# Two neighbouring ring slots filled by one DMA in a decoder layer on eight cores

**Profiler page.** The page is one execution under the profiler, slowest core; times in us unless marked ns, Lnnn a source line. Parts: engine busy times, 40 slices in busy tenths (PEclk is TensorE's granted clock), DMA queues, the critical chain, the costliest instruction groups (busy, mean ns, idle before and its releaser), DMA issues.

```text
span 737.6 us, 6110 instructions; the slowest of 8 cores (728.8 to 737.6 us)
## 1 busy us (share of the span) xinstructions
PE 466.1 (63%) x2429; PEld 219.0 (30%) x2429; DVE 346.5 (47%) x541; ACT 96.7 (13%) x228; POOL 95.5 (13%) x119
## 2 busy tenths in 40 slices
PE   0519449978967675655457586546585776556765
PEld 0417337756522221222015211101142223213211
DVE  0765467365553360842614630202976653253354
ACT  2100010101200000001112100101021232212222
POOL 1000000000000000000000000000034454343310
PEclk9858859987997897888558787768687898888976
DMA  8999999999999999999999999999999999999991
GB/s 269 338 336 338 340 333 346 341 342 345 339 347 339 339 346 338 338 341 342 344 344 336 324 319 343 330 341 332 342 334 323 344 338 333 330 325 330 341 320 76
DMA packets 25674, 242.35 MB, mean 329 GB/s; under 512 B 5467, under 2 KB 6235, under 8 KB 6363
## 3 DMA queue, kind: packets, MB, share of 16 engines
q0 software_dynamic: 16560, 144.29, 56.7%
q1 hardware_dynamic: 8496, 97.22, 40.0%
q10 hardware_dynamic: 590, 0.45, 0.2%
HBM read 260.59 MB, written 0.26 MB: 354 GB/s over the span
## 4 chain that ended last, share of the span: by engine, by line
DMA 70%; PE 16%; DVE 9%; issue 2%; another core or an unknown queue 2%; ACT 2%; POOL 0%; DVEq 0%; POOLq 0%
DMA ring<-w_ada 19%; DMA wring<-w_p 17%; DMA v_rows<-v_experts,idx_v 9%; DMA wring<-w_pq 6%; DMA wring<-w_out 6%; DMA wring<-w_uk 5%; DMA u_rows<-u_experts,idx_m 4%; DMA wring<-w_gate 3%; DVE acc L1028 2%; PE ps L489 2%; DVE u_rows L1308 2%; PE ps L476 2%; PE ps L650 2%; PE ps L838 1%
## 5 line engine op out<-in xcount | busy, mean ns | idle before, releaser
L1028 DVE SCALAR_TENSOR_TENSOR acc<-ring,small,acc 128x1024 f32<-128x1024 f32 (+1 forms) x105 | 182.8, 1741 | 96.8 <-DMA ring<-w_ada 93.7
L489 PE MATMUL ps<-wring,hT 128*128 128x512 f32 x128 | 78.0, 766 | 52.8 <-DMA wring<-w_p 52.0
L1308 DVE SCALAR_TENSOR_TENSOR u_rows<-u_rows,ps 128x1024 f32<-128x1024 f32 x64 | 75.1, 1218 | 36.9 <-PE ps L766 21.4
L389 POOL DMA_DIRECT2D ring<-w_ada x40 | 21.3, 535 | 344.5 <-DVE acc L1028 343.7
L476 PE MATMUL ps<-hT,wring 128*128 128x256 f32 x256 | 60.5, 390 | 0.0
L489 PEld LDWEIGHTS ps<-wring,hT 128*128 128x128 f32 x128 | 30.0, 246 | 100.6 <-DMA wring<-w_p 63.2
L838 PE MATMUL ps<-v_rows,mixw 128*32 128x512 f32 x256 | 40.7, 705 | 26.6 <-DMA v_rows<-v_experts,idx_v 24.0
L395 POOL DMA_INDIRECT u_rows<-u_experts,idx x32 | 31.7, 992 | 186.5 <-DVE idx_v L1234 133.1
L476 PEld LDWEIGHTS ps<-hT,wring 128*128 128x128 f32 x256 | 48.1, 193 | 13.0 <-issue 7.0
L766 PE MATMUL ps<-hbw,sel 96*128 96x512 bf16 x128 | 41.1, 435 | 8.7 <-DVE u_rows L1308 7.4
L471 PE MATMUL ps<-hT,wring 128*128 128x256 f32 x128 | 35.9, 430 | 16.9 <-ACT hT L872 16.9
(11 more groups left out here) (291 smaller groups left out, 437.4 us busy)
## 6 DMA issues: line engine op xcount, KB each, us to landing
ring<-w_ada POOLq DMA_DIRECT2D x40, 2048.0 KB, 32.9
wring<-w_p SPq DMA_DIRECT2D x16, 1408.0 KB, 30.5
wring<-w_out SPq DMA_DIRECT2D x8, 2048.0 KB, 21.3
wring<-w_pq SPq DMA_DIRECT2D x8, 2048.0 KB, 21.5
wring<-w_gate SPq DMA_DIRECT2D x7, 2048.0 KB, 23.6
wring<-w_p SPq DMA_DIRECT2D x8, 1600.0 KB, 26.4
wring<-w_uq SPq DMA_DIRECT2D x3, 1536.0 KB, 36.6
hT<-x_all SPq DMA_DIRECT2D x1, 2048.0 KB, 13.5
```

The source lines that it names most:

```text
L389: pool.dma_start(ring[:, n % RING, :], src).then_inc(ada_full[n % RING], 16)
L489: mm(ps[:, n, :], hT[:, k, t * P:(t + 1) * P], w_tile(m)[:, c * 512:(c + 1) * 512], start=k == 0, stop=k == KD - 1)
L1028: ins = stt(a, src, cs[:, k:k + 1], a, ALU.mult, ALU.add)
L1308: stt(half, half, 1.0, flat(ps[:, 1 + 2 * hf:3 + 2 * hf, :]), ALU.mult, ALU.mult, accum_out=dots[:, i, hf:hf + 1]).then_inc(u_dot, 1)
```

**Timings so far.**

| What | Before |
|---|---|
| time, median of 3 runs | 744.26 us (742.9 to 744.94) |
| profiled execution: span of the slowest core | 737.6 us |
| PE busy, DVE busy | 466.1 us, 346.5 us |
| DMA packets, bytes | 25674, 242.35 MB |
| DMA, mean rate | 329 GB/s |
| share of the chain of waits | DMA 70%, PE 16%, DVE 9% |

**Task.**

```python
mod = (cs @ w_ada[l] + b_ada[l]).reshape(B, 6, 1, D_MODEL)
...
h = rmsnorm(x, g_pre_mix[l]) * (1.0 + scale1) + shift1
proj = h @ w_in[l]
q_lat, kv_lat, k_rope, mq, mk, mv = jnp.split(proj, offsets, axis=-1)
o_mla = mla_group(q_lat, kv_lat, k_rope, g_q_lat[l], w_uq[l], g_kv_lat[l], w_ukv[l])
o_moba = moba_group(mq, mk, mv)
o = jnp.concatenate([rmsnorm(o_mla, g_out_mla[l]), rmsnorm(o_moba, g_out_moba[l])], axis=-1)
x = x + gate1 * rmsnorm(o @ w_out[l], g_post_mix[l])
h2 = rmsnorm(x, g_pre_ffn[l]) * (1.0 + scale2) + shift2
y2 = peer(h2, w_peer_q[l], sub_keys_1[l], sub_keys_2[l], u_experts[l], v_experts[l])
x = x + gate2 * rmsnorm(y2, g_post_ffn[l])
```

**Change tried.** The tiles of each ring are taken in twos. One DMA fills two neighbouring slots, with one row a partition that holds both tiles' rows (a last tile without a partner goes alone); the weights are laid out for it in HBM ahead of the launch, one tensor a pair. A ring then has two semaphores, one a pair of slots; a pair's DMA waits until both tiles that had its slots before have been used, and a reader of either tile waits for the whole pair. Tiles, their order and their readers stay. The second tile of a pair begins right behind the first, wherever that ends.

```diff
--- before.py
+++ after.py
@@ -91,6 +91,9 @@
     FIRST[_name] = len(TILES)
     TILES += [(_name, _i, _width) for _i in range(_count)]
     END[_name] = len(TILES)
+
+
+PAIRS = [sum(w for _, _, w in TILES[m:m + 2]) for m in range(0, len(TILES), 2)]
 
 
 
@@ -305,8 +308,8 @@
 
         ld_vec, ld_x, ld_cst, ld_turn, ld_wide, st_out = map(sem, ("ld_vec", "ld_x", "ld_cst", "ld_turn", "ld_wide", "st_out"))
         own_in, own_mm, own_ev = map(sem, ("own_in", "own_mm", "own_ev"))
-        w_full = [sem(f"w_full{q}") for q in range(WRING)]
-        ada_full = [sem(f"ada_full{q}") for q in range(RING)]
+        w_full = [sem(f"w_full{q}") for q in range(WRING // 2)]
+        ada_full = [sem(f"ada_full{q}") for q in range(RING // 2)]
         u_full = [sem(f"u_full{q}") for q in range(ROWS)]
         v_full = [sem(f"v_full{q}") for q in range(ROWS)]
         w_used, ada_used, ones_ok, c_exp, c_ok = map(sem, ("w_used", "ada_used", "ones_ok", "c_exp", "c_ok"))
@@ -344,7 +347,9 @@
             return oh[:, t // OH, :, t % OH]
 
         def w_tile(m):
-            return wring[:, m % WRING, :]
+
+            pair, at_ = m // 2 % (WRING // 2), m % 2 * TILES[m // 2 * 2][2]
+            return wring[:, 2 * pair:2 * pair + 2, :].rearrange("p s c -> p (s c)")[:, at_:at_ + TILES[m][2]]
 
         turn = cst[0:ROPE, C_COS:C_COS + 4 * T].rearrange("p (f s t) -> p f s t", f=2, s=2)
 
@@ -369,11 +374,12 @@
             sp.dma_start(flat(hT[:, :, :]), args["x_all"]).then_inc(ld_x, 16)
             sp.dma_start(cst[:, 0:C_LOADED], args["cst"]).then_inc(ld_cst, 16)
             sp.dma_start(turn[:, :, 1, :], args["turn"]).then_inc(ld_turn, 16)
-            for m, (name, i, width) in enumerate(TILES):
-                if m >= WRING:
-                    sp.wait_ge(w_used, m - WRING + 1)
-                i += G2_RING if name == "gate2" else 0
-                sp.dma_start(w_tile(m)[:, 0:width], args[f"w_{name}"][i]).then_inc(w_full[m % WRING], 16)
+            for j in range(len(PAIRS)):
+                if 2 * j >= WRING:
+                    sp.wait_ge(w_used, 2 * j - WRING + 2)
+                pair = j % (WRING // 2)
+                dst = wring[:, 2 * pair:2 * pair + 2, :].rearrange("p s c -> p (s c)")[:, 0:PAIRS[j]]
+                sp.dma_start(dst, args[f"w{j}"]).then_inc(w_full[pair], 16)
             for b in range(2):
                 half = slice(b * (CB // 2), (b + 1) * (CB // 2))
                 sp.wait_ge(f_out, b + 1)
@@ -382,11 +388,14 @@
 
         @block.gpsimd
         def _(pool):
-            for n in range(ADA_TILES + G2_RING):
-                if n >= RING:
-                    pool.wait_ge(ada_used, ada_done(n - RING))
-                src = args["w_ada"][n] if n < ADA_TILES else args["w_gate2"][n - ADA_TILES]
-                pool.dma_start(ring[:, n % RING, :], src).then_inc(ada_full[n % RING], 16)
+            for j in range(ADA_TILES // 2):
+                if 2 * j >= RING:
+                    pool.wait_ge(ada_used, ada_done(2 * j - RING + 1))
+                pair = j % (RING // 2)
+                pool.dma_start(flat(ring[:, 2 * pair:2 * pair + 2, :]), args["w_ada"][j]).then_inc(ada_full[pair], 16)
+            pool.wait_ge(ada_used, ada_done(ADA_TILES - RING + 1))
+            pair = ADA_TILES // 2 % (RING // 2)
+            pool.dma_start(ring[:, 2 * pair, :], args["w_ada_rest"]).then_inc(ada_full[pair], 16)
 
             def gather(table, n, own, multi, row, full):
 
@@ -434,7 +443,7 @@
             mm = nc.tensor.matmul
 
             def w_wait(m):
-                pe.wait_ge(w_full[m % WRING], 16 * (m // WRING + 1))
+                pe.wait_ge(w_full[m // 2 % (WRING // 2)], 16 * (m // WRING + 1))
 
             def mod_sum(g):
 
@@ -712,7 +721,7 @@
                 for i in range(lo, hi):
                     n, m = ADA_TILES + i, FIRST["gate2"] + i - G2_RING
                     if i < G2_RING:
-                        pe.wait_ge(ada_full[n % RING], 16 * (n // RING + 1))
+                        pe.wait_ge(ada_full[n // 2 % (RING // 2)], 16 * (n // RING + 1))
                         w = ring[:, n % RING, :]
                     else:
                         w_wait(m)
@@ -1015,7 +1024,7 @@
 
                 for n in range(lo, hi):
                     g, i, per_tile, cols = ada_group(n)
-                    dve.wait_ge(ada_full[n % RING], 16 * (n // RING + 1))
+                    dve.wait_ge(ada_full[n // 2 % (RING // 2)], 16 * (n // RING + 1))
                     if i == 0 and g >= 2:
                         dve.wait_ge(mod_mm, g - 1)
                     for kk in range(per_tile):
@@ -1410,6 +1419,12 @@
         "u_experts": np.ascontiguousarray(a["u_experts"][0]),
         "v_experts": np.ascontiguousarray(a["v_experts"][0]),
     }
+    streams = {name: shared.pop(f"w_{name}") for name, _, _ in STREAM}
+    shared["w_ada"] = np.ascontiguousarray(shared["w_ada"].reshape(-1, 2, P, SLOT).transpose(0, 2, 1, 3).reshape(-1, P, 2 * SLOT))
+    shared["w_ada_rest"] = streams["gate2"][0]
+    for j in range(len(PAIRS)):
+        shared[f"w{j}"] = np.concatenate([streams[name][i + (G2_RING if name == "gate2" else 0)]
+                                          for name, i, _ in TILES[2 * j:2 * j + 2]], 1)
     maps = []
     for core in range(CORES):
         maps.append({**shared, "cst": tables(core), "turn": turns(core),
```

**After the run.** New time over old: 1.0306, so slower.

The kernel after takes 767.54 us (median of 4 runs, 765.67 to 769.48) against 744.31 us before (4 runs): 1.0306 times as long, 95% interval 1.0265 to 1.0347, or 23.2 us more. The profiled execution's span is 766.5 us on its slowest core, core 1 (before: 737.6 us). The two spans lie 28.9 us apart and the times 23.2 us, since the profiled execution of the kernel before was some 5 us quicker than its own kernel's other runs (an estimate: in the profiled execution of the kernel after the time is 1.8 us above the span).

A forecast was written before the change was run, and what follows sets the result against it. The prediction took the kernel to be bound by its DMA transfers, with bytes unchanged. It summed 3 us at the norms and 1 us elsewhere, less 2 us of seams, to +2 us on 744.3: 746 us, range 736 to 756.

The forecast's parts named there:

- the late refill: Both rings: a pair refilled only when both halves are used, leaving 4.19 MB, 12.5 us, in flight; before three tiles, 18.7 us.
- The direction, slower: Whole kernel: chance of slower 0.43, same 0.27, faster 0.30.
- the kernel is bound by its transfers: From 20 to 720 us: DMA engines busy 0.93 to 1.04 of every stretch, PE and DVE waiting for tiles.
- longer rows are not cheaper: Weight queues: 8.7 KB packets at 21.6 GB/s per engine, 11.4 KB at 20.6; rival: 1.5% faster weight stages, 737 us; faster 0.30.
- The first term: Norms between w_out and w_pq: pair held 13.9 us, engines dry 1.4 us and some 2 us more; 3 us.
- The second term: Both rings: the other pair's 12.5 us in flight covers the 7 us in which PE uses a pair.
- The third term: Lone last tile of gate2 and the start, w_ada streaming alone: perhaps one or two more gaps; 1 us elsewhere.
- The fourth term: Seams between DMAs, one ring streaming, dips to 316 GB/s: half as many DMAs may win 1 to 2 us; 2 us summed.

**Why the prediction was wrong.**

The forecast was 746 us, 2 us slower; the kernel became 23.2 us slower.

**The main cause.** The change made both rings coarse in two ways at once: two slots are refilled only when both tiles are used, and a reader of the first tile waits for both. So the DMA engines, busy 0.93 to 1.04 of nearly every stretch before, stood idle for 13.9 us between 20 and 350 us and 12.5 us between 430 and 510 us, 25 us more than before (on the slowest core). With the old DMAs of one tile and only this rhythm put in, the kernel took 768.97 us and had the same gaps; the change took 767.54 us. Neither half does it alone: the late refill by itself took 747.86 us, with 2.5 and 1.7 us of idle in the two stretches, the wait for the pair by itself 750.97 us, with 7.0 and 1.9 us. With only one of the two, tiles still come free, or are used, one at a time, and less of a wait passes with nothing in flight.

**What was right.** The direction, slower, which had the largest chance, 0.43; that the kernel is bound by its transfers, and that time is lost where they stop; that a pair straddling the norms between w_out and w_pq makes such a stop; that longer rows are not cheaper. The reading behind the last was weaker than what came of it: it took a queue's mean packet of 8.7 KB for its rows, but that mean mixes w_ada's rows of 16 KB with gathered rows of 8 KB and short packets (the page of the profile before counts 5467 under 512 B over all queues). Fed stretches of 40 to 60 us before show 327 to 344 GB/s, and those after show no more, 339 GB/s from 250 to 300 us. The Trainium skill, page "HBM Reference", section "Specifications (TRN2)", puts a core's share of its HBM at about 358 GB/s when both cores of a domain stream. The trace fits that: the page of the profile before counts 354 GB/s read from HBM over the span. The Trainium skill, page "DMA: Bandwidth & Descriptors", section "Measured (HBM→SBUF, 128 partitions, SWDGE, issued from GpSimd)", lists for one core alone 341 GB/s at 1 MB a transfer and 425 at 16 MB. With all eight cores streaming no such rise is seen here: from DMAs of mostly 1.4 to 2 MB to DMAs of mostly 2.8 to 4 MB the time went from 768.97 to 767.54 us at the same rhythm, within the intervals.

**The step that was left out: the reader's wait for the whole pair.** The forecast priced the late refill, that a pair of slots is filled again only when both tiles have been used. That a reader of the first tile now waits for the second has no term in its sum. The late refill alone took 747.86 us, near the 746 us forecast, with 1.8 us of idle at the norms (share 0.82 from 470 to 480 us); with the reader's wait added it took 768.97 us. The sum put all stops of the transfers at 4 us; they measured 26 us.

**The first term: the stop at the norms, put at 3 us and as the only sure one.** The last tile of w_out and the first of w_pq share a pair, which is in use through the norms between them. The stop measured 6.9 us (shares 0.49 and 0.13 in the two stretches of 5 us from 490 us). The forecast let the other pair be wholly in flight, 12.5 us of flow, when the straddling pair lands. It was not: the pair lands at 483.9 us, the shares fall some 9 us later, and PE frees the pair only after 14.6 us, at 498.45 us. The other pair was sent at 474.8 us, 7.4 us behind the straddling one at 467.4 us, so it was already part of the way. With the small DMAs in the rhythm of pairs, cutting the pairs at the ends of the stages closed this stop, share 0.22 to 1.00, and nearly closed the one at 460 us, 0.66 to 0.95; both together gave 5.5 us back (763.5 us against 768.97 us).

**The second term: the 7 us in which TensorE uses a pair, said to be covered.** In w_out TensorE holds one pair for 12.5 us (454.8 to 467.3 us), because the products for the gates stand between its two tiles and because TensorE, after 7.51 us without work, runs at a granted clock of 0.51 from 450 to 460 us (its lower level, 1.2 GHz): 3.64 us a tile and 5.34 us for the small products, 2.78 us for the same before. Before, the two tiles with the small products between them took 9.8 us (430.75 to 440.55 us), so 7 us was too little by that trace already. The hold of 12.5 us comes with 5.3 us of idle from 455 to 470 us that the sum did not have.

**The third term: 1 us for all other gaps, expected at the start and at the last tile of gate2.** From 20 to 350 us, where the forecast named no gap beyond the start, it was 13.9 us. Nine of them lie after 300 us, where the readers wait for each other: VectorE's next sums wait for TensorE's sum of the kv norm (24.19 us) and for a root of ScalarE that stands behind TensorE's next pair (15.90 us), while w_ada's queue sends nothing from 282.3 to 337.7 us. A late pair in one ring so holds up the refill of the other. The root kept VectorE waiting for 17.43 us before as well, without idle engines. With the weights' ring alone in pairs (752.88 us) the first 350 us had 0.0 to 1.1 us of idle over the eight cores. With w_ada's ring alone in pairs (753.22 us) it was 0.0 to 2.9 us on six cores, but 10.8 and 8.4 us on two, where TensorE's granted clock was 0.81 in the gap; so pairs in that ring alone can open it too. The gaps after 430 us need the weights' ring alone, which then feeds the engines alone: 10.3 us with that ring in pairs, none with only the other.

**The fourth term: 2 us won at the seams between DMAs.** Half as many DMAs won nothing that shows: 767.54 against 768.97 us at the same rhythm. The dips to 316 GB/s that it was read from are those of the slowest core, which moved 333 GB/s from 430 to 510 us; the other seven moved 335 to 347 with the same small DMAs.

**What stays open.** Idle time is 19 of the 28.9 us between the two profiled spans; in the other 10 us busy engines moved the same bytes more slowly. Some 5 us of the 28.9 are only that the profiled execution of the kernel before was a quick one. The rest is not explained. With pairs on w_ada's ring alone the engines of the slowest core were busy throughout and the kernel still took 753.22 us, some 9 us more than before (interval 3.6 to 15), at 330 to 334 GB/s between 100 and 300 us instead of 342. The kernel after also moves 320 GB/s from 60 to 100 us at a share of 1.00, where it was 338. Long rows are not needed for it: with small DMAs it is 324 in the same rhythm, and 331 from 100 to 200 us with the reader's wait for the pair alone. Nor is it a neighbour's gain: from 60 to 100 us all eight cores of the kernel after move less, 320 to 331 GB/s, against 335 to 340 before.

**What to carry to other kernels.**

A ring's depth is counted in what is in flight while its reader is held up, not in bytes of SBUF: with four slots in two pairs the same 8 MB hold one refill in flight where there were three, and most of the loss came only when refill and reading were both made coarse (768.97 us, against 747.86 and 750.97 us for one of the two). So a forecast needs a term for the reader's wait as well as one for the refill. Before tiles are merged, look for the longest hold of a reader inside a pair (a stage's end, small work between two tiles, a wait on another engine) and compare it with what the other pair has still to send at that moment, not with its whole size. When transfers already keep the DMA engines busy throughout, as here at 327 to 344 GB/s, larger ones may have nothing to win. If a merged DMA is wanted, cutting the pairs where the stages end (5.5 us here) and keeping the other ring fine (some 14 us here) are the two things to try; they were not tried together.

**What the runs showed of the hardware.**

Doubling the rows of the weights, from mostly 11 to 16 KB to 22 to 32 KB, and the DMAs with them, left the time of the same rhythm at 767.5 against 769.0 us, and the rate in a fed stretch at 339 GB/s in both (250 to 300 us). Unexpected was the lower rate of engines that show no idle time: 330 GB/s from 100 to 200 us with 4 MB DMAs on one queue and single tiles on the other, against 342 before. And TensorE, kept waiting 7 to 9 us for a pair, worked at its lower clock right after such waits, 3.64 us a tile against 1.92 us. It did so before too, after 4.34 us without work, and its busy time over the whole kernel is the same, 466.1 us before and 465.2 us after. What the pairs change is that a slow tile now holds two slots.
